# Moving half of the next chunk's squares of a hybrid decoder layer from the V projection to the K projection

## The edit

For chunks 1 to 14, the V projection held eight squares: one after the last matmul of column group 0 and one after that of column group 2, in each of the four row tiles. Now the V projection holds four, after column group 2 of each row tile, and the K projection holds the other four, in part 5 (of 0 to 7) of heads 0 to 3. The order of the squares and their number (eight a chunk) stay, as do RS at head 4 and all other slots. Chunk 0 keeps its eight in K.

```diff
         elif slot[0] == "V":
             _, i, cg, part = slot
-            if part == 7 and cg in (0, 2) and 1 <= n and n + 1 < NCH:
-                out.append(("SQ", 8 * (n + 1) + 2 * i + cg // 2))
+            if part == 7 and cg == 2 and 1 <= n and n + 1 < NCH:
+                out.append(("SQ", 8 * (n + 1) + i))
...
             if n == 0 and 3 <= h <= 6 and part in (1, 5):
                 out.append(("SQ", 8 + 2 * (h - 3) + part // 5))
+            if 1 <= n < NCH - 1 and h < 4 and part == 5:
+                out.append(("SQ", 8 * (n + 1) + 4 + h))
             if (h, part) == ((4, 7) if n > 0 else (7, 3)) and n + 1 < NCH:
                 out.append(("RS", n + 1))
```

## The program it belongs to

```python
def rmsnorm(x, g):
    y = xf * lax.rsqrt(jnp.mean(xf * xf, axis=-1, keepdims=True) + EPS)
    return (y * g).astype(x.dtype)
...
h = rmsnorm(x, norm_g[l])
proj = h @ w_in[l]
...
# forgetting attention, 8 heads of 128, causal, in 128-query blocks
s = einsum('bqhd,bkhd->bhqk', qi, k) * scale
s = where(mask, s + (ci[..., :, None] - cT[..., None, :]), -inf)
p = softmax(s); out = einsum('bhqk,bkhd->bqhd', p, v)
```

## The kernel as it stood

| What | Before |
| --- | --- |
| median time | 1623.94 us |
| profiled execution's own time | 1625.61 us |
| its span, slowest core (core 2) | 1624.1 us |
| spans of the eight cores | 1612.0 to 1624.1 us |
| TensorE matmul (PE) busy | 1585.7 us, 98% |
| ScalarE (ACT) busy | 916.9 us, 56% |
| VectorE (DVE) busy | 750.6 us, 46% |
| granted TensorE clock, core 2 | 0.997 |
| share of PE in the chain that ended last | 89% |
| squares (L294, ACT) | x128, 134.7 us, mean 1052 ns |

### One profiled run, no edit

One profiled execution on the slowest core, in us unless ns is written; L12 is line 12 of the kernel. 1 busy time (PEld: TensorE's weight loads), 2 busy tenths in 40 slices (PEclk: granted clock), 3 DMA queues, 4 the chain that ended last, 5 costly groups with the idle time before them and its releaser, 6 DMA issues.

```text
span 1624.1 us, 32822 instructions; the slowest of 8 cores (1612.0 to 1624.1 us)
## 1 busy us (share of the span) xinstructions
PE 1585.7 (98%) x10749; PEld 963.0 (59%) x10888; DVE 750.6 (46%) x1740; ACT 916.9 (56%) x1809; POOL 132.7 (8%) x270
## 2 busy tenths in 40 slices
PE   7899999999999999999999999999999999999998
PEld 4565884455656565656565656556565655664444
DVE  5399997522443343334333434343343334432344
ACT  6543343624868686868686767665564643422332
POOL 1001100120000000000000000000002025611000
PEclk9999999999999999999999999999999999999999
DMA  9999965675505070607060624335182452459443
GB/s 243 225 185 214 195 159 91 147 206 135 144 6 147 14 157 14 144 14 156 15 155 17 156 37 122 59 111 120 38 169 42 115 118 56 115 98 218 165 134 107
DMA packets 60742, 193.30 MB, mean 119 GB/s; under 512 B 16804, under 2 KB 21540, under 8 KB 53284
## 3 DMA queue, kind: packets, MB, share of 16 engines
q0 software_dynamic: 13792, 65.54, 25.3%
q1 hardware_dynamic: 42198, 121.19, 24.2%
q10 hardware_dynamic: 4592, 4.46, 0.8%
HBM read 242.02 MB, written 12.58 MB: 157 GB/s over the span
## 4 chain that ended last, share of the span: by engine, by line
PE 89%; DMA 6%; issue 2%; ACT 1%; DVE 1%; another core or an unknown queue 0%; POOL 0%; SPq 0%; ACTq 0%; DVEq 0%; POOLq 0%
PE pm L1185 25%; PE pm L1199 25%; PE pmm L740 9%; PE pO L1252 8%; PE pS L1230 7%; PE pm L1280 7%; PE pmm L734 5%; DMA xp<-x_all 2%; DMA wv<-w_out 2%; DMA wb<-w_pack 2%; DMA xb<-x_own 1%; PE pmm L743 1%; PE pmm L738 0%; PE pmm L736 0%; PE pmm L725 0%
## 5 line engine op out<-in xcount | busy, mean ns | idle before, releaser
L1185 PE MATMUL pm<-wv,xT 128*128 128x384 bf16 (+1 forms) x3072 | 514.8, 310 | 0.3
L1199 PE MATMUL pm<-xT,wk 128*128 128x512 bf16 x1978 | 493.3, 379 | 3.6
L1185 PEld LDWEIGHTS pm<-wv,xT 128*128 128x128 bf16 x3072 | 286.3, 98 | 118.7 <-issue 0.5
L1350 ACT ACTIVATE P<-pS,bnd,rstd 128x384 bf16<-128x384 f32 (+3 forms) x376 | 224.1, 603 | 199.5 <-PE pS L1230 113.5
L1344 ACT ACTIVATE P<-pS,bdg,rstd 128x128 bf16<-128x128 f32 x392 | 179.2, 457 | 182.9 <-PE pS L1230 151.8
L1199 PEld LDWEIGHTS pm<-xT,wk 128*128 128x128 bf16 x2048 | 184.6, 98 | 149.2
L1252 PEld LDWEIGHTS pO<-V,P 128*128 128x128 bf16 x2192 | 177.9, 98 | 115.5 <-issue 8.4
L1252 PE MATMUL pO<-V,P 128*128 128x129 bf16 x2192 | 241.2, 221 | 2.5 <-DVE P L1456 0.4
L1347 ACT ACTIVATE P<-pS,bnd,rstd 128x384 bf16<-128x384 f32 (+2 forms) x392 | 239.4, 611 | 0.0
L1230 PE MATMUL pS<-qT,KT 128*128 128x384 bf16 (+3 forms) x677 | 221.8, 328 | 2.5 <-ACT P L1347 1.9
L1375 DVE TENSOR_SCALAR V<-pm,rstd 128x384 bf16<-128x384 f32 (+1 forms) x192 | 109.8, 572 | 191.3 <-PE pm L1185 191.3
(11 more groups left out here) (190 smaller groups left out, 1037.4 us busy)
## 6 DMA issues: line engine op xcount, KB each, us to landing
xp<-x_all SPq DMA_DIRECT2D x128, 512.0 KB, 4.7
xT<-x_t POOLq DMA_DIRECT2D x32, 1024.0 KB, 11.3
wb<-w_pack POOLq DMA_DIRECT2D x44, 512.0 KB, 15.5
xp<-w_in SPq DMA_DIRECT2D x32, 512.0 KB, 7.3
xb<-x_own SPq DMA_DIRECT2D x8, 1024.0 KB, 12.7
xo<-x_own SPq DMA_DIRECT2D x8, 1024.0 KB, 7.2
out<-obuf SPq DMA_DIRECT2D x14, 512.0 KB, 3.3
wv<-w_out POOLq DMA_DIRECT2D x8, 512.0 KB, 21.9
```

Of the source, the lines that this page charges most:

```text
L1185: inst = e.matmul(out=pm[gi % 2][:, 0:w], lhsT=x_[:, k, i * 128:(i + 1) * 128], rhs=wv[:, k, c0:c0 + w], start=(k == 0), stop=(k == 15))
L1199: inst = e.matmul(out=pm[gi % 2][:], lhsT=wk[:, k, h * 128:(h + 1) * 128], rhs=x_[:, k, :], start=(k == 0), stop=(k == 15))
L1350: inst = e.activation(out=P[t % NPB][:, 0:128 * w], in_=pS[t % 2][:, 0:128 * w], func=AF.Exp, bias=bnd[c % 2][:, kt, h:h + 1], scale=r_)
```

## Measured

The changed kernel takes 1629.72 us against 1624.28 us (medians of 11 runs each, interleaved on one chip). So it is slower by about 4.4 us (2.6 to 6.0), where 3 to 4 us less was forecast.

A forecast was written before the change was run, and what follows sets the result against it. TensorE was taken to bound the kernel in the chunk loop. Savings of 5.6 us in V plus about 2 us of long stall, less 4 us in K, gave a net gain of 3 to 4 us: 1620.5 us, range 1614 to 1626 us.

The forecast's parts named there:

- TensorE bounds the chunk loop, and only what a square makes a score wait counts: Chunk loop: TensorE idle only 10.7 us over 1100 us; a square matters only by the wait it gives a score matmul.
- A square that leaves V saves about 0.1 us, 5.6 us over 56: V projection: about 56 squares leave, each saving an estimated 0.1 us, a third of the one case seen; 5.6 us.
- a single stall of 0.28 us: Trace before the change: after the square at 734.43, scores started at 736.52 instead of 736.24, a loss of about 0.28 us.
- A square gives back about 0.07 us in K: K projection: each moved square costs about 0.07 us there, where ticks come as densely; 4 us in all.
- The strongest way to the other side: K: squares between two-part exps delay a score 0.28 us in each of 56 cases, V gains nothing; 16 us more, 1640 us.
- The waits of squares for xp loads go, and the longest stalls with them: V: wider spacing lets loads land, so the squares' 14.7 us of waits mostly go; about 2 us gained from the long stall.
- The shown idle of 10.7 us as a cap on the gain: Chunk loop: TensorE's shown idle of 10.7 us over 1100 us caps the net gain near 10 us.

## Review

### Why the prediction was wrong

The main cause of the measured outcome: two of the four squares that the change put into each K projection, those at heads 1 and 3, stand right behind the first of a head's four two-part exps, at a place where two score matmuls stand close together (0.88 us instead of 1.30 us). The score matmul that needs the delayed exp's pS buffer waits, and the products behind it come later too. Over chunks 1 to 8 that costs every core 7.5 us: K takes 577.8 us instead of 570.4 us. Lost is here what lies between the starts of two matmuls beyond (columns)/2.4 ns, the spacing at full pace. With only those two squares in K the loss stayed whole (9.1 us lost in K) and the kernel stood at 1.0020 of the time before; with only the other two, at heads 0 and 2, it vanished (1.6 us, as before the change) and the kernel stood at 0.998. The changed kernel stood at 1.0027. The cores work in pairs (0 and 1, 2 and 3, and so on), and one of each reaches the output projection later. On this later core, which sets the kernel's time, what V gave back cancels this (V and K together 1153.0 us, against 1152.0 to 1155.0 before). What is left there is the entry of the output projection, where it now loses 6.9 to 8.1 us instead of 2.1 to 4.6; with the load of w_out cut short this loss is gone and the two kernels tie.

- **TensorE bounds the chunk loop, and only what a square makes a score wait counts: right.** With the costly places empty, K is back at 570.5 us though it holds two squares.
- **A square that leaves V saves about 0.1 us, 5.6 us over 56: right in kind, too large, and wrongly spread.** V fell from 578.7 to 575.2 us, 3.5 us. Nearly all of that was one square per chunk, the first, followed by 0.27 to 0.78 us of lost time in chunks 1 to 8; most others cost nothing, and past chunk 8, with 32 ticks a chunk, hardly any did. That first square stood, as the costly ones in K do, among the two-part exps of a head. The mean of 0.1 us came from a single stall of 0.28 us and had no account of which squares stall.
- **A square gives back about 0.07 us in K: this term failed, and turned the sign.** It was taken as 4 us in all, because K has ScalarE's emptier stretches; measured were 7.5 us. The share of busy time (26.80 of 38 us) says what fits on average; what counts is the two or three exps behind the square. At heads 0 and 2, in the run of single-part exps, a square costs nothing; at heads 1 and 3 it costs 0.47 us. The strongest way to the other side named this mechanism, with 0.28 us for each of 56 squares and 16 us, which would have been 1640 us; the stated range left it out, and it was right in kind and too large.
- **The waits of squares for xp loads go, and the longest stalls with them: right, but the 2 us put down for it did not reach the end.** The waits fell from 14.7 us to none on the slowest core's chunk loop, worth 3 to 6 us in V. The step left out what they did: they fell mostly on one core of each pair, already 2.3 to 5.8 us behind where V begins, and put it 7.4 to 8.5 us behind its partner. Now both reach the output projection 1.8 to 2.9 us apart, the later one loses 6.9 to 8.1 us there instead of 2.1 to 4.6 us, and its granted clock falls on the way. That the loss goes with the distance is shown by taking the xp waits away from the kernel before with no square moved (xp's loads cut to a quarter): the distance fell to 2.2 to 3.2 us and the loss rose to 6.5 to 9.2 us. With w_out's load cut short the loss went to 0.2 us or less, and the two kernels tied (0.9971 and 0.9975 of the kernel before).
- **The shown idle of 10.7 us as a cap on the gain: not put to the test, as nothing was gained, and the idle shown is not the loss.** On core 0 of the changed kernel the profile names 1.6 us of waits of scores for exps, while starts set against the columns show 9.1 us lost in K. The matmul in flight covers the first part of each stall.

The sum for the later core, which sets the time: K +7.5, V -3.5 and a further -3 to -6 for the xp waits, the entry of the output projection +4.2 (7.5 against 3.3 us in the mean of four), so between +2 and +5; measured +4.4 us. For the earlier core: +7.5 - 3.5 and about +1.2 at the entry, +5.2 at the most; it does not set the time.

Why a smaller distance makes the load of w_out later is not shown. The eight row blocks that the entry needs last took, from the first issue to the last landing, 31.2 to 31.9 us on the earlier cores and 33.7 to 35.1 us on the later ones before the change, and 32.6 to 33.1 and 35.6 to 37.9 us after it; the last K projection, which hides them, takes 29.5 to 29.8 us. By these times the loads of the two cores overlap in all these cases. The Trainium skill states in "HBM Reference", Specifications (TRN2): "The two NeuronCores of a domain share its bandwidth." No run here shows that this is the reason. The rates of the changed kernel's core 4 do not show it either:

```profile
1495.00:1500.00 5.00, 4.95 (x26) 2.37 (x26) 1.73 (x3) 0.24 (x1) 0.00 (x0) 1.00 1.02 164
1500.00:1505.00 5.00, 1.39 (x8) 0.48 (x5) 0.00 (x0) 0.67 (x2) 0.00 (x0) 0.86 1.00 264
1505.00:1510.00 5.00, 3.66 (x10) 1.42 (x11) 0.69 (x1) 0.72 (x2) 0.00 (x0) 0.50 1.00 363
```

The 173 GB/s from 1485 to 1500 us and the 363 GB/s from 1505 to 1510 us belong to different loads. In the first stretch all but nothing is queue q0, which carries w_out; in the second it is q1, with the loads that the output projection itself issues (queue, kind: packets, MB, share of the DMA engines; first stretch, then second):

```profile
q0 software_dynamic: 705, 2.57, 103.5%
```

```profile
q1 hardware_dynamic: 250, 1.80, 98.6%
```

What stays open, beside the way in which the distance acts: the split of the 6.9 to 8.1 us between the wait for w_out (3.8 to 5.3 us on cores 0, 3 and 4) and the matmuls at the lower clock was not separated by a run.

### What to carry to other kernels

Place side work on a busy engine by the instructions right behind it, not by the busy share of the stretch: list the next two or three consumers and the time until each is needed. Before counting a removed wait as gain, see which core it delays, since a wait on one core of a pair sets its distance from its partner, and here a large load that follows came later when that distance was small. Small stalls of TensorE are read from starts against columns, as the idle shown hides most of them.

### What the runs showed of the hardware

TensorE's clock fell after short pauses at the entry of the output projection. On core 4 of the changed kernel it paused up to 5.3 us there, the granted clock was at 0.50 (1.2 GHz) from 1505 to 1510 us, as the last row of its stretches above shows, and back at 1.00 from 1515 us on. On core 1 of the same run, with a wait of 1.0 us, it stayed at 1.00.

A square of 1024 columns takes 1052 ns in the mean (1039 to 1089 ns on core 2 of the kernel before), whatever stands around it. The Trainium skill, "ScalarE: Activation LUTs", What ACT_TABLE_LOAD costs, gives 186 ns + 0.833 ns for each column for an activation with immediate scale and bias, by which an estimate for 1024 columns is 1039 ns; the trace agrees within about 1%.
